# A 160-column feed-forward tile for the sample and block 1, and feed-forward weights cast from f32 on load in later tiles

**Trace summary.** One profiled execution on the slowest core, in us unless ns is written; L12 is line 12 of the kernel. 1 busy time (PEld: TensorE's weight loads), 2 busy tenths in 40 slices (PEclk: granted clock), 3 DMA queues, 4 the chain that ended last, 5 costly groups with the idle time before them and its releaser, 6 DMA issues.

```text
span 1801.1 us, 38534 instructions; the slowest of 8 cores (1790.7 to 1801.1 us)
## 1 busy us (share of the span) xinstructions
PE 1655.8 (92%) x13468; PEld 978.4 (54%) x13670; DVE 1005.6 (56%) x2754; ACT 813.6 (45%) x1532; POOL 96.4 (5%) x180
## 2 busy tenths in 40 slices
PE   1689977888999999999999999999999999999997
PEld 0345545665555555555555555555555555555443
DVE  4367656766655665566556655665566556554210
ACT  4577634654543454345434543454345434442210
POOL 2210011100000000000000000000000000000000
PEclk9999987889999999999999999999999999999998
DMA  9899768897233523342334233423342334224543
GB/s 199 201 207 209 162 105 220 154 215 219 106 112 130 173 106 112 129 171 106 112 130 170 106 112 130 170 106 112 129 171 106 108 130 162 94 87 150 171 164 117
DMA packets 49547, 260.11 MB, mean 144 GB/s; under 512 B 5712, under 2 KB 9712, under 8 KB 25680
## 3 DMA queue, kind: packets, MB, share of 16 engines
q1 hardware_dynamic: 25872, 172.79, 28.1%
q0 software_dynamic: 23488, 84.84, 20.9%
HBM read 260.99 MB, written 34.48 MB: 164 GB/s over the span
## 4 chain that ended last, share of the span: by engine, by line
PE 76%; DMA 10%; ACT 6%; issue 4%; DVE 3%; POOL 1%; DVEq 0%; ACTq 0%; POOLq 0%; SPq 0%
PE psp L512 24%; PE psp L490 20%; PE psp L249 13%; PE psp L341 6%; PE psp L474 6%; ACT sb_uT L679 2%; DMA sb_h2T<-w_ada 2%; DMA wdn_s<-sb_uT 2%; DMA wdn_s<-sb_fs 2%; ACT sb_PmA L679 2%; DMA wup_s<-sb_fs 1%; DMA sb_fs<-wup_s 1%; PE psp L454 1%; DMA sb_xr<-xp 1%; PE psp L442 1%
## 5 line engine op out<-in xcount | busy, mean ns | idle before, releaser
L490 PE MATMUL psp<-sb_h2T,sb_fs 128*128 128x512 bf16 x1973 | 459.4, 379 | 6.9 <-issue 2.1
L512 PE MATMUL psp<-sb_uT,sb_fs 128*128 128x512 bf16 x1975 | 458.6, 379 | 5.2 <-issue 2.1
L490 PEld LDWEIGHTS psp<-sb_h2T,sb_fs 128*128 128x128 bf16 x2048 | 192.3, 98 | 206.2 <-issue 6.0
L512 PEld LDWEIGHTS psp<-sb_uT,sb_fs 128*128 128x128 bf16 x2048 | 192.8, 98 | 205.1 <-issue 2.7
L679 ACT ACTIVATE sb_uT<-psp 128x512 bf16<-128x512 f32 (+1 forms) x294 | 177.0, 602 | 237.4 <-PE psp L490 223.9
L1063 DVE SCALAR_TENSOR_TENSOR sb_xr<-psp,sb_modT,sb_xr 128x128 f32<-128x128 f32 (+1 forms) x320 | 120.0, 425 | 262.5 <-PE psp L474 136.5
L249 PE MATMUL psp<-sb_win,sb_hT 128*128 128x512 bf16 (+3 forms) x1018 | 229.5, 366 | 8.7 <-ACT sb_PmA L679 5.0
L1053 DVE TENSOR_TENSOR sb_uT<-sb_uT 128x512 bf16<-128x512 bf16 x256 | 108.3, 423 | 184.7 <-ACT sb_uT L679 181.8
L249 PEld LDWEIGHTS psp<-sb_win,sb_hT 128*128 128x128 bf16 (+1 forms) x1056 | 104.7, 101 | 114.7 <-issue 24.1
L679 ACT ACTIVATE sb_sq<-sb_xr 128x1024 f32<-128x1024 f32 x44 | 90.9, 2065 | 107.9 <-DVE sb_rs L1073 77.8
L341 PE MATMUL psp<-sb_hT,sb_win 128*128 128x128 bf16 (+1 forms) x2112 | 127.5, 219 | 3.4 <-DVE sb_GA L1053 3.4
(11 more groups left out here) (231 smaller groups left out, 1825.0 us busy)
## 6 DMA issues: line engine op xcount, KB each, us to landing
sb_fs<-wup_s SPq DMA_DIRECT2D x64, 1024.0 KB, 4.8
sb_fs<-wdn_s SPq DMA_DIRECT2D x64, 1024.0 KB, 5.2
sb_xr<-xp SPq DMA_DIRECT2D x8, 2048.0 KB, 14.6
sb_xb<-xmb SPq DMA_DIRECT2D x32, 512.0 KB, 6.5
ym<-sb_xr POOLq DMA_DIRECT2D x64, 256.0 KB, 4.5
sb_xr<-xm POOLq DMA_DIRECT2D x12, 1024.0 KB, 7.9
sb_fs<-w_ada POOLq DMA_DIRECT2D x24, 256.0 KB, 20.6
sb_h2T<-w_ada POOLq DMA_DIRECT2D x24, 256.0 KB, 19.4
```

The costliest lines, as they stand in the source:

```text
L490: i = e.matmul(pb, lhsT=fs[q % 2][:, kc, (s % 4) * 128:(s % 4 + 1) * 128], rhs=h2T[u % 2][:, kc, :], start=(kc == 0), stop=(kc == KC - 1))
L512: i = e.matmul(pb, lhsT=w[:, j, :], rhs=uT[:, j, :], start=(j == 0), stop=(j == 31))
```

**Old kernel.**

| what | value |
|---|---|
| median time of 3 runs | 1803.34 us |
| profiled execution, span of the slowest core (core 6) | 1801.1 us |
| spans of the 8 cores | 1790.7 to 1801.1 us |
| TensorE busy | 1655.8 us (92%) |
| VectorE busy / ScalarE busy | 1005.6 us (56%) / 813.6 us (45%) |
| mean granted TensorE clock, by core | 0.974 to 0.979 |
| share of TensorE in the chain that ended last | 76% |
| share of DMA in that chain | 10% |

**Reference program.**

```python
def trunk_layer(x, c, mixers, w_ada, b_ada, g_norm1, w_in, b_gates, g_q, g_k, sinks,
                g_mlstm_out, w_out, g_norm2, w_up, w_down):
    sh1, sc1, ga1, sh2, sc2, ga2 = ada_modulation(c, w_ada, b_ada, x.dtype)
    h = rmsnorm(x, g_norm1) * (1 + sc1) + sh1
    z = h @ w_in
    ...
    h_m, attn, state = mixers(mq, mk, mv, log_i, log_f, aq, ak, av, sinks)
    ...
    mix = jnp.concatenate([h_m.reshape(B, L, M_W).astype(x.dtype), attn.astype(x.dtype)], axis=-1) @ w_out
    x = x + ga1 * mix
    h2 = rmsnorm(x, g_norm2) * (1 + sc2) + sh2
    u = jnp.square(jax.nn.relu(h2 @ w_up))
    x = x + ga2 * (u @ w_down)
    return x, state
```

**Change tried.** Block 1 leaves tile 0 and joins the sample in a feed-forward tile f = 0 of 160 columns (`h2A`, its results in the first ten rows of `uT`), in the second half of step 3 and in steps 4 and 5. Blocks 2 to 4 make tile f = 1 of 384 columns in steps 6 to 9; tiles f = 2 to 8 have 512 columns, as before. Tile 0's slabs go to five places and are not stored. In tiles f = 1 and f = 2 all 16 slabs, and in f = 3 the odd ones, are again loaded from the f32 input with a cast, by GpSimd's queue, into the two buffers `fs`; the even slabs of f = 2 and the odd ones of f = 3 are stored to the scratch as well. From f = 4 on all slabs, and in f = 3 the even ones, come from the scratch through SyncE's queue. On GpSimd's queue the loads stand between the stores of the outputs. The norms of blocks 4 and 5 go by the later form (`LE = 3`).

```diff
-        h2s = sb("h2s", [128, KC, TS], BF16)
-        uT = sb("uT", [128, 32, 512], BF16); uTs = sb("uTs", [128, 32, TS], BF16)
+        h2A = sb("h2A", [128, KC, TA], BF16)
+        uT = sb("uT", [128, 32, 512], BF16)
+        uA = uT[:, 0:10, :].rearrange("p a b -> p (a b)").rearrange("p (s t) -> p s t", t=TA)
...
-        early = lambda k: 1 <= k <= 5
+        LE = 3
+        early = lambda k: 1 <= k <= LE
...
+        NF = NMT + 1
+        FL = [("up", s) for s in range(32)] + [("dn", s) for s in range(32)]
...
+        def cols_of(f):
+            return TA if f == 0 else 384 if f == 1 else 512
...
+        slot_a = [uT[:, 10:18, :], uT[:, 18:26, :], fs[0][:, :, :], fs[1][:, :, :], h2T[1][:, :, :]]
+
+        def slab_of(f, i):
+            return slot_a[i % 5] if f == 0 else fs[i % 2][:, :, :]
...
+        def used(f, i):
+            return ("p_up", 32 * f + 4 * (i + 1)) if i < 8 else ("p_dn", 8 * f + i - 7)
+
+        def cast(f, i):
+            return f <= 2 or (f == 3 and i % 2 == 1)
+
+        def kept(f, i):
+            return (f == 2 and i % 2 == 0) or (f == 3 and i % 2 == 1)
...
         def ffn_upto(k, x, pos):
-            if 2 <= k <= 5:
-                n = 4 * (k - 2) + (x >= 9) + (x >= 11) + (x >= 12) + (x >= 14)
-                a = pos.get("s", 0)
-                pos["s"] = max(a, n)
-                return 0, FS[a:n]
-            u, q = divmod(k - 6, 4)
-            if k < 6 or u >= NMT:
-                return u, []
-            n = 0 if k == 6 and x < 5 else len(FL[u]) * (16 * q + x) // 64
...
+            if 3 <= k <= 5:
+                f, n = 0, max(0, x - 8) if k == 3 else 8 + 56 * (16 * (k - 4) + x) // 32
+            else:
+                f, q = divmod(k - 2, 4)
+                if k < 6 or f >= NF:
+                    return 0, []
+                n = 64 * (16 * q + x) // 64
...
+            def load_slab(f, i):
+                if f == 0:
+                    if i < 5:
+                        if i < 2:
+                            e.wait_ge(S("p_pkv"), 1)
+                            e.wait_ge(S("p_stp"), NPT)
+                        else:
+                            e.wait_ge(S("p_mod"), (9, 10, 12)[i - 2])
+                    else:
+                        e.wait_ge(S(used(0, i - 5)[0]), used(0, i - 5)[1])
+                elif f == 1 and i < 2:
+                    e.wait_ge(S("p_dn"), 5 + i)
+                else:
+                    pf, pi = (f, i - 2) if i >= 2 else (f - 1, i + 14)
+                    e.wait_ge(S(used(pf, pi)[0]), used(pf, pi)[1])
+                    if kept(pf, pi):
+                        e.wait_ge(S("st_fs%d" % (pi % 2)), 16 * (pi // 2 + 1))
+                src = wup_d[i] if i < 8 else wdn_d[i - 8].rearrange("p j n -> p (j n)").rearrange("p (a b) -> p a b", b=512)
+                e.dma_start(out=slab_of(f, i), in_=src).then_inc(S(ld_of(f, i)[0]), 16)
+                if kept(f, i):
+                    dst = wup_s[i] if i < 8 else wdn_s[i - 8].rearrange("p j n -> p (j n)").rearrange("p (a b) -> p a b", b=512)
+                    e.wait_ge(S(ld_of(f, i)[0]), ld_of(f, i)[1])
+                    e.dma_start(out=dst, in_=slab_of(f, i)).then_inc(S("st_fs%d" % (i % 2)), 16)
...
+            load_upto(1, 1)
+            e.wait_ge(S("d_y"), 8)
+            e.dma_start(out=ys_d, in_=xrs[:]).then_inc(S("st_ys"), 16)
...
                 for c in range(KC):
-                    e.wait_ge(S("d_y"), 8 * u + c + 1)
+                    load_upto(u + 1, 15) if c >= 6 else load_upto(u + 1, 10 + c)
+                    if c >= 6:
+                        load_upto(u + 2, c - 6)
+                    e.wait_ge(S("d_y"), 8 * (u + 1) + c + 1)
                     e.dma_start(out=ym_d[u, c], in_=xr[u % 2][:, c, :]).then_inc(S("st_ya" if c < 4 else "st_yb"), 16)
```

More of the change, by code:

```diff
@@ L16 @@
 TS = 32
+TA = 128 + TS
 N_CORES = 8
@@ L152, in build_program @@
         place = {}
-        early = lambda k: 1 <= k <= 5
-        parts1 = lambda i_: i_ >= 8
-        parts2 = lambda k: k >= 5
-        mix_of = lambda k: mixE if k <= 5 else mixT
+        LE = 3
+        early = lambda k: 1 <= k <= LE
+        parts1 = lambda i_: i_ >= LE + 3
+        parts2 = lambda k: k >= LE
+        mix_of = lambda k: mixE if k <= LE else mixT
         sq2_of = lambda k: sqE if early(k + 1) else sqf[:, :]
@@ L176, in mu_to @@
             return C["stm"] if k == 0 else GA[:, 8:12]
[L178 to L190, removed]
@@ L206, in slab_free, with xt_of, h2_of @@
[L206 to L210, removed]
+        NF = NMT + 1
+        FL = [("up", s) for s in range(32)] + [("dn", s) for s in range(32)]
+        def xt_of(f):
+            return max(f - 1, 0)
+        def cols_of(f):
+            return TA if f == 0 else 384 if f == 1 else 512
+        def h2_of(f):
+            if f == 0:
+                return h2A[:, :, :]
+            return h2T[xt_of(f) % 2][:, :, 128:512] if f == 1 else h2T[xt_of(f) % 2][:, :, :]
@@ new lines, in u_of, with ld_of @@
+        def u_of(f):
+            return uA if f == 0 else uT[:, :, 0:cols_of(f)]
+        slot_a = [uT[:, 10:18, :], uT[:, 18:26, :], fs[0][:, :, :], fs[1][:, :, :], h2T[1][:, :, :]]
+        def slab_of(f, i):
+            return slot_a[i % 5] if f == 0 else fs[i % 2][:, :, :]
+        def ld_of(f, i):
+            if f == 0:
+                return ("ld_sl%d" % (i % 5), 16 * (i // 5 + 1))
+            nth = sum(cast(g, j) == cast(f, i) for g in range(1, f + 1) for j in range(i % 2, 16 if g < f else i + 1, 2))
+            return ("ld_fc%d" % (i % 2) if cast(f, i) else "ld_fs%d" % (i % 2), 16 * nth)
@@ new lines, in used @@
+        def used(f, i):
[4 more added lines that the diff above has]
+            return (f == 2 and i % 2 == 0) or (f == 3 and i % 2 == 1)
+        def ffn_upto(k, x, pos):
+            if 3 <= k <= 5:
[5 more added lines that the diff above has]
+                n = 64 * (16 * q + x) // 64
+            a = pos.get(f, 0)
+            pos[f] = max(a, n)
+            return f, FL[a:n]
@@ L479, in ffn @@
             def ffn(k, x):
-                u, groups = ffn_upto(k, x, pos)
+                f, groups = ffn_upto(k, x, pos)
+                N = cols_of(f)
                 for kind, s in groups:
                     if kind == "up":
-                        q = 16 * u + s // 4
+                        i = s // 4
                         if s == 0:
-                            e.wait_ge(S("d_h2g"), u + 1)
+                            e.wait_ge(S("d_h2g"), f + 1)
+                            if f == 0:
+                                e.wait_ge(S("d_h2s"), 1)
@@ L486, in ffn @@
                         if s % 4 == 0:
-                            e.wait_ge(S("ld_fs%d" % (q % 2)), 16 * (q // 2 + 1))
-                        pb = fring(("up", u, s), "a_re", 32 * u + s + 1)
+                            e.wait_ge(S(ld_of(f, i)[0]), ld_of(f, i)[1])
+                        pb = fring(("up", f, s), "a_re", 32 * f + s + 1)
                         for kc in range(KC):
-                            i = e.matmul(pb, lhsT=fs[q % 2][:, kc, (s % 4) * 128:(s % 4 + 1) * 128], rhs=h2T[u % 2][:, kc, :], start=(kc == 0), stop=(kc == KC - 1))
@@ L491, in ffn @@
[L491 to L501, removed]
+                            m = e.matmul(pb[:, 0:N], lhsT=slab_of(f, i)[:, kc, (s % 4) * 128:(s % 4 + 1) * 128], rhs=h2_of(f)[:, kc, :], start=(kc == 0), stop=(kc == KC - 1))
@@ L502, in ffn @@
+                        m.then_inc(S("p_up"), 1)
+                    else:
                         c, g = divmod(s, 4)
-                        q = 16 * u + 8 + c
+                        i = 8 + c
                         if g == 0:
-                            e.wait_ge(S("ld_fs%d" % (q % 2)), 16 * (q // 2 + 1))
-                            pb = fring(("dn", u, c), "d_y", 8 * u + c + 1)
+                            e.wait_ge(S(ld_of(f, i)[0]), ld_of(f, i)[1])
+                            fring(("dn", f, c), "d_y", 8 * f + c + 1)
@@ L507, in ffn @@
                         if c == 0:
-                            e.wait_ge(S("d_sq"), 32 * u + 8 * g + 8)
-                        pb = bank(place[("dn", u, c)])
-                        w = fs[q % 2].rearrange("p a b -> p (a b)").rearrange("p (j n) -> p j n", n=128)
+                            e.wait_ge(S("d_sq"), 32 * f + 8 * g + 8)
+                        pb = bank(place[("dn", f, c)])
+                        w = slab_of(f, i).rearrange("p a b -> p (a b)").rearrange("p (j n) -> p j n", n=128)
@@ L511, in ffn @@
                         for j in range(8 * g, 8 * g + 8):
-                            i = e.matmul(pb, lhsT=w[:, j, :], rhs=uT[:, j, :], start=(j == 0), stop=(j == 31))
+                            m = e.matmul(pb[:, 0:N], lhsT=w[:, j, :], rhs=u_of(f)[:, j, :], start=(j == 0), stop=(j == 31))
                         if g == 3:
[L514 to L524, removed]
+                            m.then_inc(S("p_dn"), 1)
@@ L874, in ffn @@
             def ffn(k, x):
-                u, groups = ffn_upto(k, x, pos)
```

(112 more changed lines are left out.)

27 lines of the change are left out of this document (5 added, 22 removed).

**Estimate beforehand.** It took TensorE to set the time in the tiles (busy 177.4 of 180 us), with slack in the sample's steps. 1803 - 17 + 31 = 1817 us, less 7 us for the stores, gave 1810 us, range 1782 to 1842.

**Effect.** Slower: a run takes 1.4% more time than it did.

Against the kernel before the change takes 1.0143 times as long, 95% interval 1.0124 to 1.0162: 1802.9 x 1.0143 = 1828.7 us, 26 us more. (In some executions of the changed kernel the cores of one die ran at a lower clock, and those took 1983 to 2067 us; all numbers here are from the others, which took 1825.5 and 1832.2 us.)

What follows compares the result with a forecast made beforehand.

Steps and rivals of the forecast that it cites:

- the forecast loss: Whole kernel: 1803 - 17 + 31 = 1817 us, less 7, so 1810 us; chance of slower 0.57.
- the mechanism: Cast loads, two buffers: a slab lands 10.3 us after issue at best, with 9.4 us per slab in the 384-column tile.
- the forecast of 31 us for the three tiles: Waits for slabs: 21 us in the 384-column tile, 10 in the next, little in the third.
- moving block 1 saves 28 us and costs 11: First full tile's matmuls fall from 115 to 87 us; early steps grow from 16 to 38, 11 staying; net -17 us.
- slack in the early steps: Sample's steps: TensorE busy 32.4 us of 40, so slack takes half of the 22 us of added matmul work.
- The credit for fewer stores: Early steps: some waits and low clock should go with the stores, 7 us off the 1817 us.

**Why the prediction was right in direction and too low.**

The prediction said 1810 us, range 1782 to 1842, slower as the likeliest; measured were 1828.7 us. The direction and the range held; the forecast loss was 7 us and the measured one 26.

In what follows tile 0 is the one of 160 columns, tile 1 that of 384, tiles 2 and 3 the next two of 512, and the early part is the stretch from the scores of block 3 to those of block 6. Lengths of stretches are means of the eight cores.

**The main cause.** The cast loads of tiles 1 to 3, with the stores that go with them, cost 31.6 us (an estimated 4 us either way): with both taken out, and the weights of those tiles read as bf16 from five slabs in the scratch (not the right weights for most), the kernel took 1797.1 us against 1828.7. In the three tiles' stretches it is 11.4 + 9.7 + 8.7 = 29.8 us. The run took out the f32 source, the cast, the loads' place on GpSimd's queue and the stores together; only the stores were set apart. The prediction had named the mechanism, that with two buffers a slab must land while one other slab is used, and put 31 us on it. A cast load lands after 8.6 to 10.3 us in tile 1 (median, by core); a slab is in use for 161/16 = 10.1 us there on average and for about 11.3 us in a tile of 512 columns. Without the casts a slab from the bf16 scratch lands after 5.8 us, and no wait for a slab is left in the tiles. The Trainium skill, "DMA: Bandwidth & Descriptors", section "Anatomy of one DMA — SWDGE (gpsimd) path", fits a transfer issued by GpSimd as 2.0 us and its bytes at 436 GB/s; for the 2 MB read here that is an estimated 6.8 us. The traces of the change have medians of 7.8 to 11.3 us by core and tile, and they decide.

**That the forecast of 31 us for the three tiles came so near the 29.8 was in part luck.** Expected were waits of 21, 10 and nearly 0 us in tiles 1, 2 and 3; TensorE waited for slabs for 7.2, 4.3 and 1.0 us, 12.5 in all. The rest of the 29.8 us is 5.5 us of waiting for a late input tile and an estimated 9 us at a lower clock, neither of which the prediction had there, and some waits on VectorE. The late input tile of tile 3 comes from the order on the issuing queue: GpSimd waited 9.63 us for a slab to land before it could store it, and the next input tile stood behind. With that one store issued after the input tile, the step it hit fell from 53.0 to 47.6 us; the whole kernel took 1.0129 of the time before against 1.0143, which the intervals do not tell apart. The same page and section of the Trainium skill say that a semaphore wait of a DMA happens on the sequencer that issues it; the trace agrees, the wait of 9.63 us stands on GpSimd's queue. With the casts left in but nothing stored in tiles 2 and 3 the kernel took 1811.2 us, 17.5 less than the change (an estimated 5 us either way); the stretches of these two tiles were 5.3 and 7.8 us shorter.

**The step that failed: that moving block 1 saves 28 us and costs 11.** Free of casts, the stretch of tile 1 is 19.9 us shorter than before, not 28, and the early part of the change is 13.7 us longer, not 11; with the 2.1 us of tile 1's saving that fall into the early part it is 22.0 and 15.8. From one matmul's start to the next (medians in the traces) 32 columns take 25 ns, 160 take 69, 384 take 163 and 512 take 216. So 512 matmuls of 32 and 512 of 512 columns are 123.4 us, and 512 of 160 and of 384 are 118.8: the work moved, only 4.6 us of it went. The sample's narrow matmuls cost little to begin with: 25 ns. The Trainium skill, "TensorE: Matmul & The Clock Gate", section "Back-to-back issue gap", has a floor of 25 ns for 1 to 64 columns, and the trace agrees at 32 columns. The gain thus hung on slack in the early steps. The prediction let it take half of the added work, without a row that says so, and there was less of it than the busy share of 32.4 in 40 us seemed to say: with the reloads of tile 0 taken out as well, the early part was still 9.4 us longer than before. How much of that is columns is open, as the change also moved matmuls into the early part, passes tile 0 through 32 activations where the sample took 8, and takes blocks 4 and 5 by another order.

Nor did tile 1 give all that its columns save, 5.4 us in a step and not 16 x 8 x 0.053 = 6.8: TensorE was busy for 38.2 us of a step's 40, at a clock of 1.00. With less to do beside them, the mixers' own waits came out: TensorE waited 5.4 us in the tile for ScalarE's results on `lf` and `PmA`, 0.5 us before.

**The credit for fewer stores was not there.** The prediction took off 7 us for early waits and low clock that would go with the stores. The clock did rise, on core 3 from 0.78 to 1.00 between 371 and 407 us, but no time came of it: TensorE's waits for slabs in the early part fell only from 6.4 to 4.6 us, and the DMA stayed full there (1.02) with the reloads alone. The reloads cost 4.3 us of the 13.7: without them the early part took 111.8 us and not 116.1.

**The sum.** By stretches, against the forecast of 7 us: casts -1, tile 1's saving +8, early part +3, the missing credit +7, and two stretches that the forecast left alone, the last tile -2.9 and blocks 0 to 3 -0.8; together 13, which makes the 19.9 us of the mean core. The other 6 us to the 26 measured lie between the mean core and the slowest one and between two executions: the core that ended last lost 15.8 us in tile 2 where the mean lost 9.6. Why the last tile was 2.9 us shorter than before no run here explains.

**What to carry to other kernels.**

Before moving narrow work into a wider matmul, multiply out both sides with the interval from start to start at each width: from 160 columns on the measured intervals went with the columns (69, 163 and 216 ns at 160, 384 and 512), and moving them gains only as much as the other place has true slack. Price a prefetch through two buffers by the landing time of the load against the time that the other buffer is in use: here landings of 7.8 to 11.3 us against 10 to 11 us on average left 12.5 us of waits for slabs in three tiles, where loads that landed after 5.8 us left none. Add what the waits bring with them, here an estimated 9 us of lower clock. And on a queue that issues in order, look for a store that waits for its own load and stands ahead of a load that the compute engine needs; here that cost one step 5.4 us.

**What the runs showed of the hardware.**

- Taking work from TensorE went with a lower clock: with 32 instead of 160 columns in the early tile the granted clock of two windows on core 3 fell from 1.00 and 0.96 to 0.76 and 0.74, and the stretch took 117.3 us against 116.1. TensorE's levels are 1.2 and 2.4 GHz, so a mean of 0.75 is half of the time at each.
- With single waits of 1 to 5 us the granted clock of windows of some 50 us was mostly 0.94 to 0.97, in a stretch that had been at 1.00; with the cast loads taken out it was 1.00 again in all four steps of each of the three tiles, on every core.
- From start to start a matmul took 25, 69, 163 and 216 ns at 32, 160, 384 and 512 columns, and 56 ns at 128, each with its own weight load.
- A load of 1 MB in bf16 landed in 5.2 to 5.8 us (medians of two pages) from the bf16 scratch, and in 7.8 to 11.3 us (medians by core and tile) from f32 with a cast. In the second of these tiles the medians were 8.3 to 10.0 us without stores beside them and 8.7 to 11.3 with them.
